# A decoder trunk on 8 cores: the convolution's taps as two items of the order, and the gate's product ahead of B's

**Profiler page.** The page is one execution under the profiler, slowest core; times in us unless marked ns, Lnnn a source line. Parts: engine busy times, 40 slices in busy tenths (PEclk is TensorE's granted clock), DMA queues, the critical chain, the costliest instruction groups (busy, mean ns, idle before and its releaser), DMA issues.

```text
span 2814.3 us, 53884 instructions; the slowest of 8 cores (2798.6 to 2814.3 us)
## 1 busy us (share of the span) xinstructions
PE 2678.1 (95%) x18106; PEld 1501.1 (53%) x18176; DVE 1628.9 (58%) x3982; ACT 985.6 (35%) x2750; POOL 151.5 (5%) x286
## 2 busy tenths in 40 slices
PE   6999999998999999999999999999999999999997
PEld 5644444444446555555444755555544666666543
DVE  2255555566782556555578355555667545655568
ACT  2133334343332333433342233434333333443320
POOL 0000000000000000000000000000000000000000
PEclk9999999999999999999999999999999999999999
DMA  7433333335344333333433544444352454444433
GB/s 213 80 53 67 59 56 62 59 53 136 134 127 101 61 68 61 68 61 68 91 132 135 115 70 76 68 76 70 67 151 107 136 89 83 76 79 82 98 129 122
DMA packets 60379, 256.21 MB, mean 91 GB/s; under 512 B 6992, under 2 KB 12560, under 8 KB 47616
## 3 DMA queue, kind: packets, MB, share of 16 engines
q0 software_dynamic: 43680, 145.18, 30.8%
q1 hardware_dynamic: 14976, 101.10, 9.9%
q10 hardware_dynamic: 1456, 6.49, 0.7%
HBM read 356.19 MB, written 45.78 MB: 143 GB/s over the span
## 4 chain that ended last, share of the span: by engine, by line
PE 78%; DVE 10%; DMA 5%; issue 3%; ACT 2%; DVEq 0%; POOL 0%; ACTq 0%; POOLq 0%
PE ps L456 53%; PE ps L564 13%; PE ps L688 3%; PE ps L488 2%; PE ps L517 2%; DMA sb_bufB<-ck 2%; DMA sb_bufA<-ck 2%; PE ps L501 2%; DVE sb_scr L1065 2%; DVE sb_scr L1069 2%; DMA sb_wbuf<-win 2%; ACT sb_scr L803 1%; PE ps L587 1%; PE ps L658 1%; DVE sb_scr L1054 1%
## 5 line engine op out<-in xcount | busy, mean ns | idle before, releaser
L456 PE MATMUL ps<-sb_bufA,sb_wbuf 128*128 128x480 bf16 (+7 forms) x4858 | 916.9, 346 | 6.7 <-DMA sb_wbuf<-win 4.1
L456 PE MATMUL ps<-sb_bufB,sb_wbuf 128*128 128x432 bf16 (+7 forms) x4862 | 825.4, 328 | 3.0 <-DVE sb_bufA L1045 2.9
L456 PEld LDWEIGHTS ps<-sb_bufA,sb_wbuf 128*128 128x128 bf16 x4864 | 459.4, 98 | 411.9 <-issue 16.2
L456 PEld LDWEIGHTS ps<-sb_bufB,sb_wbuf 128*128 128x128 bf16 x4864 | 458.6, 98 | 329.2 <-issue 10.5
L731 ACT ACTIVATE sb_Sp<-sb_Sp,sb_negm 128x257 f32<-128x257 f32 x608 | 304.8, 503 | 662.5 <-DVE sb_negm L914 662.5
L909 DVE SCALAR_TENSOR_TENSOR sb_Sp<-sb_dm,ps 128x256 f32<-128x256 bf16 x608 | 226.7, 413 | 54.0 <-PE ps L488 52.8
L739 ACT COPY sb_PTsb<-ps 128x512 bf16<-128x512 bf16 x304 | 176.2, 580 | 183.2 <-PE ps L501 180.4
L1119 POOL DMA_DIRECT2D sb_wbuf<-win x208 | 110.3, 530 | 2370.6 <-PE ps L456 1606.0
L914 DVE TENSOR_REDUCE sb_negm<-sb_Sp 128x2 f32<-128x514 f32 x304 | 209.2, 688 | 44.9 <-ACT sb_Sp L727 15.9
L564 PE MATMUL ps<-sb_wres,sb_bufB 128*128 128x512 bf16 x933 | 222.3, 386 | 8.6 <-DVE sb_bufB L1104 6.9
L894 DVE TENSOR_SCALAR sb_Pb<-sb_Sp,sb_rden 128x256 bf16<-128x256 f32 x608 | 187.9, 351 | 54.9 <-DVE sb_rden L890 53.2
(11 more groups left out here) (173 smaller groups left out, 2265.3 us busy)
## 6 DMA issues: line engine op xcount, KB each, us to landing
sb_wbuf<-win POOLq DMA_DIRECT2D x208, 512.0 KB, 5.7
sb_wres<-wout POOLq DMA_DIRECT2D x48, 512.0 KB, 8.7
xres<-sb_bufA SPq DMA_DIRECT2D x20, 1024.0 KB, 4.4
sb_bufB<-xres SPq DMA_DIRECT2D x18, 1024.0 KB, 5.2
sb_bufA<-xin SPq DMA_DIRECT2D x11, 1024.0 KB, 5.9
xres<-sb_bufB SPq DMA_DIRECT2D x10, 1024.0 KB, 4.4
sb_bufA<-xres SPq DMA_DIRECT2D x9, 1024.0 KB, 5.1
y<-sb_bufB SPq DMA_DIRECT2D x8, 1024.0 KB, 3.9
```

The lines of the kernel that those rows point to most:

```text
L456: ins = h.matmul(ps[bank][:, 0:n], lhsT=w[:, kc, :], rhs=hcols(l, kc, s, n), start=(kc == 0), stop=(kc == 15))
```

**Starting point.**

- time, median of 3 runs: 2816.82 us (2811.33 to 2905.08)
- the profiled execution's own time: 2816.03 us
- its span on the slowest core: 2814.3 us
- spans of the 8 cores: 2798.6 to 2814.3 us
- TensorE (PE) busy: 2678.1 us, 95%
- VectorE (DVE) busy: 1628.9 us, 58%
- ScalarE (ACT) busy: 985.6 us, 35%
- chain that ended last, by engine: PE 78%, DVE 10%, DMA 5%, issue 3%, ACT 2%
- granted TensorE clock, by core: 0.985 to 0.988

**Task.**

```python
for l in range(DEPTH):
    q, k, v, g_a, b_g, u, g_c = split_projection(x, w_in[l])     # u = c_gate * h_conv
    o_att = window_attention(q, k, v, sinks[l])
    cy = w[0] * ext[:, 0:t] + w[1] * ext[:, 1:t+1] + w[2] * ext[:, 2:t+2]   # ext = previous rows of u, then u
    mix = concatenate([o_att * silu(g_a), (b_g * cy) * silu(g_c)])
    x = layer_norm(ALPHA * x + mix @ w_out[l], ln_g[l], ln_b[l])
```

**Modification.** VectorE's work after the mask leaves the CH item and becomes two items of the list, CV 1 (the second tap and all of the sample tokens' work) and CV 2 (the third tap), each placed ahead of a following projection; they do not count towards the projections that a step takes. CG moves ahead of CB, and the product of all three factors is made in the CB item; the weights' column order follows. Every operation stays, with the same sizes.

```diff
@@ -139,17 +139,20 @@
             if bi == l + 1:
                 order += filler
                 filler = [("CC", c, p) for p in range(ncv)] + [("CH", c, p) for p in range(ncv)]
+                rest = []
                 if c + 1 < 8:
-                    filler += [("G", c + 1, p) for p in range(npc)] + [("Q", c + 1, p) for p in range(npc)]
-                filler += [("CB", c, p) for p in range(npc)] + [("CG", c, p) for p in range(npc)]
-                left = (6 if c + 1 < 8 else 0) + 12
+                    rest += [("G", c + 1, p) for p in range(npc)] + [("Q", c + 1, p) for p in range(npc)]
+                rest += [("CG", c, p) for p in range(npc)] + [("CB", c, p) for p in range(npc)]
+                filler += [("CV", c, 1)] + rest[:1] + [("CV", c, 2)] + rest[1:]
+                left = len(filler) - 2
                 steps_left = per_c
             order.append(("S", c, bi, i))
         if steps_left > 0:
-            pull = -(-left // steps_left)
-            order += filler[:pull]
-            filler = filler[pull:]
-            left -= pull
+            for _ in range(-(-left // steps_left)):
+                while filler[0][0] == "CV":
+                    order.append(filler.pop(0))
+                order.append(filler.pop(0))
+                left -= 1
             steps_left -= 1
         here = order
         if i >= n:
...
+                    elif kind == "CV":
+
+                        _, c, tap = item
+                        cbase = l * 24 + c
+                        j = 8 * l + c
+                        if tap == 1:
+                            e.wait_ge("conv_dve", 3 * j + 1)
+                            e.wait_ge("conv_act", j + 1)
+                            h.scalar_tensor_tensor(out=scrA[:, a0:a0 + npcs], in0=scrB[:, a0 - 1:a0 - 1 + npcs],
+                                                   scalar=cw[:, cbase + 8:cbase + 9], in1=scrA[:, a0:a0 + npcs],
+                                                   op0=ALU.mult, op1=ALU.add).then_inc(sems["conv_dve"], 1)
+                            e.wait_ge(*GR.free[GR.at[l, "SC", 0, 0]])
+                            h.tensor_copy(out=usx[:, c, :, 2:6],
+                                          in_=scrB[:, us:us + NS].rearrange("p (b t) -> p b t", b=4)).then_inc(sems["conv_smp"], 1)
+                            e.wait_ge("conv_smp", 4 * j + 1)
+                            h.tensor_scalar(out=ysx[:, :, :], in0=usx[:, c, :, 0:4], scalar1=cw[:, cbase:cbase + 1],
+                                            scalar2=None, op0=ALU.mult).then_inc(sems["conv_smp"], 1)
+                            e.wait_ge("conv_smp", 4 * j + 2)
+                            h.scalar_tensor_tensor(out=ysx[:, :, :], in0=usx[:, c, :, 1:5], scalar=cw[:, cbase + 8:cbase + 9],
+                                                   in1=ysx[:, :, :], op0=ALU.mult, op1=ALU.add).then_inc(sems["conv_smp"], 1)
+                            e.wait_ge("conv_smp", 4 * j + 3)
+                            h.scalar_tensor_tensor(out=scrA[:, us:us + NS].rearrange("p (b t) -> p b t", b=4),
+                                                   in0=usx[:, c, :, 2:6], scalar=cw[:, cbase + 16:cbase + 17],
+                                                   in1=ysx[:, :, :], op0=ALU.mult, op1=ALU.add).then_inc(sems["conv_smp"], 1)
+                            h.tensor_copy(out=ucol[:, c, 0:2], in_=scrB[:, us - 2:us]).then_inc(sems["ucol_done"], 1)
+                            h.tensor_copy(out=ucol[:, c, 2:10].rearrange("p (b t) -> p b t", b=4),
+                                          in_=scrB[:, us:us + NS].rearrange("p (b t) -> p b t", b=4)[:, :, 2:4]).then_inc(sems["ucol_done"], 1)
+                        else:
+                            e.wait_ge("conv_dve", 3 * j + 2)
+                            h.scalar_tensor_tensor(out=scrA[:, a0:a0 + npcs], in0=scrB[:, a0:a0 + npcs],
+                                                   scalar=cw[:, cbase + 16:cbase + 17], in1=scrA[:, a0:a0 + npcs],
+                                                   op0=ALU.mult, op1=ALU.add).then_inc(sems["conv_dve"], 1)
...
-                        e.wait_ge("conv_dve", 3 * j + 1)
-                        e.wait_ge("conv_act", j + 1)
-                        h.scalar_tensor_tensor(out=scrA[:, a0:a0 + npcs], in0=scrB[:, a0 - 1:a0 - 1 + npcs],
-                                               scalar=cw[:, cbase + 8:cbase + 9], in1=scrA[:, a0:a0 + npcs],
-                                               op0=ALU.mult, op1=ALU.add).then_inc(sems["conv_dve"], 1)
-                        e.wait_ge("conv_dve", 3 * j + 2)
-                        h.scalar_tensor_tensor(out=scrA[:, a0:a0 + npcs], in0=scrB[:, a0:a0 + npcs],
-                                               scalar=cw[:, cbase + 16:cbase + 17], in1=scrA[:, a0:a0 + npcs],
-                                               op0=ALU.mult, op1=ALU.add).then_inc(sems["conv_dve"], 1)
...
-                    elif kind == "CB":
-                        s, m = full[p]
-                        j = 8 * l + c
-                        e.wait_ge("conv_dve", 3 * j + 3)
-                        e.wait_ge("conv_smp", 4 * j + 4)
-                        e.wait_ge("pe_group", n + 1)
-                        h.tensor_tensor(out=scrA[:, s - 126:s - 126 + m], in0=ps[bank][:, 0:m],
-                                        in1=scrA[:, s - 126:s - 126 + m], op=ALU.mult).then_inc(sems["ring_dve"], 1)
                     elif kind == "CG":
                         s, m = full[p]
                         k = TANH_NO[l, kind, c, p]
@@ -1100,7 +1102,17 @@
                         e.wait_ge("tanh_done", k + 1)
                         h.scalar_tensor_tensor(out=Z[:, 0:m], in0=Z[:, 0:m], scalar=1.0, in1=ps[bank][:, 0:m],
                                                op0=ALU.add, op1=ALU.mult).then_inc(sems["ring_dve"], 1)
+                    elif kind == "CB":
+                        s, m = full[p]
+                        j = 8 * l + c
+                        Z = zr[(TANH_NO[l, "CG", c, p] - TANH0[l]) % 3]
+                        e.wait_ge("conv_dve", 3 * j + 3)
+                        e.wait_ge("conv_smp", 4 * j + 4)
+                        e.wait_ge("pe_group", n + 1)
+                        h.tensor_tensor(out=scrA[:, s - 126:s - 126 + m], in0=ps[bank][:, 0:m],
+                                        in1=scrA[:, s - 126:s - 126 + m], op=ALU.mult).then_inc(sems["ring_dve"], 1)
                         e.wait_ge(*GR.free[n])
+                        e.wait_ge(*GR.free[GR.at[l, "CG", c, p]])
                         h.scalar_tensor_tensor(out=mcols(l, 8 + c, s, m), in0=Z[:, 0:m], scalar=0.5,
                                                in1=scrA[:, s - 126:s - 126 + m],
                                                op0=ALU.mult, op1=ALU.mult).then_inc(sems["conv_mixed"], 1)
...
         if c + 1 < 8:
             cols += G(c + 1) + Q(c + 1)
+        cols += list(range(gc0 + j * 128, gc0 + (j + 1) * 128))
         cols += list(range(b0 + j * 128, b0 + (j + 1) * 128))
-        cols += list(range(gc0 + j * 128, gc0 + (j + 1) * 128))
```

More of the change, by code:

```diff
@@ L226, in projected @@
     def projected(self, l):
-        return self.done(l, "CG", 7, len(full_pieces(l)) - 1)
+        return self.done(l, "CB", 7, len(full_pieces(l)) - 1)
 GR = Groups()
@@ L1068, in _ @@
-                        e.wait_ge("conv_dve", 3 * j + 2)
-                        h.scalar_tensor_tensor(out=scrA[:, a0:a0 + npcs], in0=scrB[:, a0:a0 + npcs],
-                                               scalar=cw[:, cbase + 16:cbase + 17], in1=scrA[:, a0:a0 + npcs],
-                                               op0=ALU.mult, op1=ALU.add).then_inc(sems["conv_dve"], 1)
-                        e.wait_ge(*GR.free[GR.at[l, "SC", 0, 0]])
-                        h.tensor_copy(out=usx[:, c, :, 2:6],
-                                      in_=scrB[:, us:us + NS].rearrange("p (b t) -> p b t", b=4)).then_inc(sems["conv_smp"], 1)
@@ L1075, in _ @@
[L1075 to L1085, removed]
@@ L1086, in _ @@
-                        h.tensor_copy(out=ucol[:, c, 2:10].rearrange("p (b t) -> p b t", b=4),
-                                      in_=scrB[:, us:us + NS].rearrange("p (b t) -> p b t", b=4)[:, :, 2:4]).then_inc(sems["ucol_done"], 1)
-                    elif kind == "CB":
-                        s, m = full[p]
-                        j = 8 * l + c
-                        e.wait_ge("conv_dve", 3 * j + 3)
-                        e.wait_ge("conv_smp", 4 * j + 4)
-                        e.wait_ge("pe_group", n + 1)
-                        h.tensor_tensor(out=scrA[:, s - 126:s - 126 + m], in0=ps[bank][:, 0:m],
-                                        in1=scrA[:, s - 126:s - 126 + m], op=ALU.mult).then_inc(sems["ring_dve"], 1)
```

**Estimate beforehand.** TensorE, busy 95% of the span, was taken as the limit where the change acts. Gains of 39 us and 2 us, less 4 us of new waits, net 37 us: 2816.8 - 37 = 2780 us, range 2767 to 2802.

**Effect.** The kernel after takes 2763.60 us (median of 4 runs, 2758.22 to 2873.03) against 2814.07 us for the kernel before beside it (4 runs, 2810.48 to 2905.08).

A forecast was written before the change was run, and what follows sets the result against it.

The forecast's parts named there:

- The mechanism: Channel groups: VectorE's in-order block delays TensorE's next scores; an attention step passing ahead of the taps hides it, 39 us.
- The step that failed: Mixed stage: one conv block costs 0.93 + 0.30 = 1.23 us in layer 0; times 32 groups, 39 us for all layers.
- TensorE stops only at the scores: Where the change acts: TensorE stops only where VectorE has not yet read the previous step's scores, 36.4 us in 34 waits.
- The two small terms: Layer ends: 2 us gained as the last product no longer waits for the tanh; against it, 4 us of new waits.
- the 2 us that a shorter last product was to save at the layers' ends: Each layer's end: last product no longer waits for the tanh, 1.17 us on average; 2 us counted for four layers.
- The 4 us set aside for new waits in the last groups: Mostly the last group, without next gates and with short steps: 4 us of new waits, estimated as a tenth of the gain.
- The way in which it was to end slower: Both taps in one step delay the following scores by 2.97 us instead of 1.23; 56 us lost, about 2872 us; slower 0.03.

**Why the prediction named the right cause and came out too small.**

**The mechanism was right, and it is the main cause of the outcome.** A step here is one attention step of the list, read from one start of its scores to the next. The forecast said that VectorE's block behind the product u, the convolution's input (wait for ScalarE's tap, two taps, the sample tokens' operations), held up the next scores, and that letting an attention step pass ahead of it would hide it. The taps' move alone, with the products in the old order, brought the 28 channel groups that have a successor (seven in each of four layers) from 1645.7 to 1603.6 us; the whole change brings 1603.3. Shortening the block by the 1.25 us of the sample tokens' operations, with nothing moved, gave back 1.22 to 1.27 us a group there. So in these groups the loss is the overrun of VectorE's queue ahead of the scores, us for us, and the change removes it. They make 42.4 of the 55.1 us that the mixed stages, where attention steps and projections alternate, became shorter.

**The step that failed: one layer 0 step was taken for all 32 groups.** The forecast read 1.23 us from one group of layer 0 and multiplied by 32, 39 us. For layer 0 that is right: the seven groups gained 1.22 us each. But the change gained 1.37, 1.61 and 1.86 us a group in layers 1, 2 and 3, and 4.5, 3.8, 3.6 and 0.6 us in the four last groups, which have no successor. Summed, that is 55.1 us (42.4 and 12.6, rounded) instead of 39. The trace of the kernel before already showed that the steps with the block differ so; reading the start times of the scores through one group of each layer, and through a last group, would have shown that one layer 0 step stands for neither. (Of the 16.4 us between the forecast of 2780 us and the median of 2763.60 us, 2.7 are the kernel before itself, 2816.82 us in the forecast and 2814.07 us beside the result.)

Two things make the other groups dearer. The first, in the later layers, is a second way in which the same lateness reaches TensorE. The forecast said that TensorE stops only at the scores and left this out: the next gates' products also come late, and the projection that needs their PSUM bank (the memory that TensorE writes) waits. The timeline of the kernel before, layer 3, core 0 (start us, us, engine, line, instructions, [idle before]):

```profile
2322.14 0.28 PE L488 MATMUL ps<-sb_kT,sb_qbuf 64*128 64x256 bf16 x2
2322.36 4.95 PE L456 MATMUL ps<-sb_bufB,sb_wbuf 128*128 128x352 bf16 x32
2328.60 0.60 PE L488 MATMUL ps<-sb_kT,sb_qbuf 64*128 64x256 bf16 x2 [0.84 <-DVE sb_Sp L909]
2329.13 2.45 PE L456 MATMUL ps<-sb_bufB,sb_wbuf 128*128 128x336 bf16 x16
2331.99 2.55 PE L456 MATMUL ps<-sb_bufB,sb_wbuf 128*128 128x352 bf16 x16 [0.40 <-DVE sb_bufA L1045]
2334.92 0.28 PE L488 MATMUL ps<-sb_kT,sb_qbuf 64*128 64x256 bf16 x2
```

and the same steps in the kernel after, core 0:

```profile
2282.47 0.28 PE L491 MATMUL ps<-sb_kT,sb_qbuf 64*128 64x256 bf16 x2
2282.69 4.95 PE L459 MATMUL ps<-sb_bufB,sb_wbuf 128*128 128x352 bf16 x32
2288.02 0.28 PE L491 MATMUL ps<-sb_kT,sb_qbuf 64*128 64x256 bf16 x2
2288.24 4.84 PE L459 MATMUL ps<-sb_bufB,sb_wbuf 128*128 128x336 bf16 x32
2293.47 0.28 PE L491 MATMUL ps<-sb_kT,sb_qbuf 64*128 64x256 bf16 x2
```

The scores wait 0.84 us and are drawn apart from 0.28 to 0.60 us, then the projection waits 0.40 us for the gate's product (L1045); the two steps go from 6.46 + 6.32 us to 5.55 + 5.45 us. In the step with the block the loss is about 0.9 us in layer 0 as in layer 3; it is the step after it that loses 0.3 us in layer 0 and 0.9 us in layer 3. There TensorE has 352 columns a piece to do instead of 480, 5.45 us a step instead of 7.15, while VectorE's work for an attention step stays what it was; that this is why it catches up later is an inference from the two timelines, not shown by a run.

The second is the last group of a layer. It has no next gates and queries, so each step carries one or two projections, about 4 us in layer 0 with one, and the block of 7.7 us (core 0, layer 0, from the start of the last product u to the end of the samples' operations) falls into it. The longest waits of the kernel before, 4.0 us, were of this kind. Behind such a stop TensorE also lost clock. The kernel before, layer 0, core 0, shows a projection of 16 matmuls ahead of the stop and one of the same size behind it:

```profile
616.93 3.42 PE L456 MATMUL ps<-sb_bufA,sb_wbuf 128*128 128x480 bf16 x16
...
632.77 0.60 PE L488 MATMUL ps<-sb_kT,sb_qbuf 64*128 64x256 bf16 x2 [4.02 <-DVE sb_Sp L909]
633.30 5.10 PE L456 MATMUL ps<-sb_bufA,sb_wbuf 128*128 128x480 bf16 x16
```

and the row of the stretch from 633 to 636 us gives the granted clock there, 0.63 (its length, then busy us and instructions of PE, PEld, DVE, ACT and POOL, then the granted clock, then two DMA figures):

```profile
633.00:636.00 3.00, 2.93 (x10) 1.16 (x10) 2.77 (x8) 1.66 (x6) 0.00 (x0) 0.63 0.00 0
```

The matmuls took 5.10 instead of 3.42 us, so the stop of 4.02 us cost another 1.7 us. Over the whole last group the granted clock was 0.92 to 0.97 in layers 0 to 2 of the kernel before, on every core, and 1.00 in the kernel after; in the 28 other groups it was 1.00 in both. The forecast had no term for this. It is part of the 12.6 us gained in the last groups; how much was not separated.

**The two small terms.** Of the 2 us that a shorter last product was to save at the layers' ends, the waits show about 1: what the output product's matmuls waited for other engines fell from 16.0 to 15.1 us, median of the 8 cores (on core 0 only from 15.9 to 15.8, nearly all of it on the convolution's last products, a copy by ScalarE and the layer norm's sum). The 4 us set aside for new waits in the last groups is close to the 4.9 us that the kernel after waits for the scores there, but that is luck: these waits are not new, they are what is left of 12.7 us (core 0). The order of the products is worth nothing by itself: with the gate's products first and the taps left in place the kernel took 2812.67 us, ratio 1.0003. It pays only in company with the moved taps, by 6.7 us in the last groups, where it lets a product stand between the two taps; with the new order but both taps together, 4.8 of these were lost again. Part of the 6.7 us is clock: with the taps moved and the old order TensorE still stopped for 2.7 to 2.8 us, and the granted clock of the last groups was below 1.00 on most cores.

**The way in which it was to end slower** (both taps pulled into one step and waited for in full, 2872 us) did not come near: with both taps placed together, ahead of the first projection that follows, the kernel took 2770.58 us. The attention step that passes ahead of them takes the scores out of their way in either form.

**What to carry to other kernels.**

When an engine that works in order holds up the engine that limits, the price is how far its queue overruns the step, not the length of the operation. Ask first what can be reordered within the item: here, running small operations during a wait for another engine, with nothing moved, gave 44.0 of the 55.1 us, so that the move past an attention step was worth 11 us more. Size such a loss from the start times of a marker instruction in every kind of step, the shortest steps above all, and not from one instance.

**What the runs showed of the hardware.**

The table of waits undercounts what lateness costs. In the 28 groups with a successor, where the granted clock was 1.00 in both kernels, core 0 of the kernel before waited 23.8 us at the scores and 4.9 us at the projections (14 waits on the gate's products), 28.7 us in all; in the kernel after it waited at neither, and these groups were 42.4 us shorter. Part of the rest is in the busy time of the scores' matmuls, which fell from 94.8 to 89.0 us on core 0, last groups included, as they were no longer drawn apart. What remains is time in which TensorE counts as busy or its matmuls start later within a run of them, as in the variant with both taps together, where 32 projection matmuls of layer 3 took 5.14 us with no idle time beside them and take 4.84 us in the kernel after. The Trainium skill, in "Perfetto Trace Analysis", section "Per-instruction lifecycle: what the profiler-reported window actually captures", says that TensorE's ends are estimated from the size of the instruction and not observed; that agrees with start times being the better measure here. The same section says that ScalarE and VectorE take their instructions strictly first in, first out; the traces here agree: before, the scores' read stood behind both taps (starts at 2323.99, 2325.39 and 2328.04 us, layer 3, core 0), and after, with the taps listed behind it, it ran ahead of them (2283.12, then 2286.41 and 2289.29 us).

A stop of TensorE can cost its clock as well. On core 0 the stops for the scores in the last groups of layers 0 to 2 lasted 3.4 to 4.0 us in the kernel before, and the granted clock of these groups was 0.92 to 0.97 on every core, that is, at 1.2 instead of 2.4 GHz for a part of them; in the kernel after no such stop was longer than 1.0 us, and the clock was 1.00. The price shows best where the program is the same and only the clock differs: with the taps moved and the products in the old order, the last group of layer 0 took 46.31 us on the two cores with a clock of 1.00, 47.7 to 48.0 us on the five with 0.96 and 49.27 us on the one with 0.93.

The steps are very regular: across 8 cores, seven groups of a layer agreed to 0.2 us in some 340 to 470 us, at a granted clock of 1.00, while the kernels' times scatter by several us. A change of 1 us per group is settled by one profile in this stage, where the timed ratio alone left an interval up to 0.7% wide; in the last groups, where the clock moved, it is not.
